# Sample queries ahead of sample keys at the head of a paged attention

**Trace summary.** How to read it: one execution, slowest core, us unless ns; L and a number is a source line. 1 busy time by engine, 2 the same in 40 slices (tenths; PEclk the granted TensorE clock), 3 DMA queues, 4 the chain that set the end, 5 groups by cost and what they waited for, 6 DMA issues and landing times.

```text
span 1009.2 us, 12482 instructions
## 1 busy us (share of the span) xinstructions
PE 925.3 (92%) x4255; PEld 505.0 (50%) x4255; DVE 372.9 (37%) x1799; ACT 159.9 (16%) x402; POOL 40.8 (4%) x61
## 2 busy tenths in 40 slices
PE   6999999999999989987999989775999999989997
PEld 5888888763444433433344333333674444444333
DVE  2143541022222222214597756788112221222113
ACT  2102001022000000002323220223313000000001
POOL 3000110000000000000000000000000000000000
PEclk9999999999999999999999998766899999999999
DMA  9912648029999999999679999998817989999992
GB/s 360 383 57 93 209 146 332 1 112 412 391 393 419 423 423 421 419 412 392 242 255 342 403 335 400 411 410 350 347 41 277 418 319 422 425 421 418 421 417 77
DMA packets 62783, 326.75 MB, mean 324 GB/s; under 512 B 6188, under 2 KB 6412, under 8 KB 51832
## 3 DMA queue, kind: packets, MB, share of 16 engines
q1 hardware_dynamic: 57392, 312.56, 77.3%
q0 software_dynamic: 4432, 11.10, 3.5%
q10 hardware_dynamic: 896, 2.30, 0.6%
HBM read 323.10 MB, written 6.52 MB: 327 GB/s over the span
## 4 chain that ended last, share of the span: by engine, by line
PE 72%; DMA 13%; DVE 9%; SPq 3%; issue 2%; ACT 2%; ACTq 0%; DVEq 0%; POOLq 0%
PE bank L1202 16%; PE bank L1027 12%; DMA ring<-in_moe_w_gate 10%; PE bank L1234 8%; PE bank L1347 7%; PE bank L1081 6%; PE bank L1178 4%; DVE ring L1808 4%; PE bank L1498 3%; SPq L465 3%; PE bank L1462 2%; DMA h_rows<-arena 2%; PE bank L1364 2%; PE bank L1022 1%; PE bank L1323 1%
## 5 line engine op out<-in xcount | busy, mean ns | idle before, releaser
L1202 PE MATMUL bank<-ring,arena 128*64 128x512 f32 x1024 | 230.8, 604 | 17.0 <-DMA ring<-in_moe_w_gate 14.0
L1202 PEld LDWEIGHTS bank<-ring,arena 128*64 128x64 f32 x1024 | 76.7, 139 | 161.0 <-issue 159.6
L1027 PE MATMUL bank<-arena,ring 128*128 128x264 f32 x512 | 120.4, 393 | 0.1
L1234 PE MATMUL bank<-ring,arena 128*64 128x512 f32 x512 | 113.4, 595 | 2.0 <-ACT arena L761 2.0
L1808 DVE CUSTOM_DVE_ANT_0 ring<-ring,bank 128x128 f32<-128x128 f32 x512 | 110.8, 280 | 8.4 <-PE bank L1364 7.0
L1027 PEld LDWEIGHTS bank<-arena,ring 128*128 128x128 f32 x512 | 96.8, 192 | 16.4
L1712 DVE TENSOR_TENSOR xT<-xT,bank 128x264 f32<-128x264 f32 x128 | 54.2, 428 | 123.2 <-PE bank L1178 122.1
L1347 PE MATMUL bank<-ring,arena 128*128 128x512 f32 x192 | 93.1, 635 | 1.2 <-ACT arena L880 1.2
L1234 PEld LDWEIGHTS bank<-ring,arena 128*64 128x64 f32 x512 | 36.2, 137 | 67.6 <-issue 65.2
L1178 PE MATMUL bank<-arena 128*128 128x264 f32 x256 | 67.1, 399 | 1.8 <-ACT arena L766 1.7
L1347 PEld LDWEIGHTS bank<-ring,arena 128*128 128x128 f32 x192 | 37.2, 202 | 52.5 <-issue 49.5
(11 more groups left out here) (255 smaller groups left out, 787.8 us busy)
## 6 DMA issues: line engine op xcount, KB each, us to landing
ring<-in_moe_w_gate SPq DMA_DIRECT2D x32, 2048.0 KB, 21.2
ring<-in_moe_w_up SPq DMA_DIRECT2D x28, 2048.0 KB, 18.1
ring<-in_moe_w_down SPq DMA_DIRECT2D x28, 2048.0 KB, 16.4
ring<-in_cache_k SPq DMA_DIRECT2D x64, 512.0 KB, 9.1
ring<-in_cache_v SPq DMA_DIRECT2D x64, 512.0 KB, 7.6
ring<-in_a_w_in SPq DMA_DIRECT2D x7, 2048.0 KB, 34.4
ring<-in_a_w_out SPq DMA_DIRECT2D x4, 2048.0 KB, 7.9
ring<-in_moe_w_up SPq DMA_DIRECT2D x8, 1024.0 KB, 9.6
```

Of the source, the lines that this page charges most:

```text
L1027: return mm(bank[:, 0:T], slot(base + k // 2, 2)[:, k % 2, j * P:(j + 1) * P], hT[:, k, :], start=(k == 0), stop=(k == KT - 1))
L1202: last = mm(bank[64 * e:64 * e + 64, :], hg[:, int(odd), k, CAP * e:CAP * (e + 1)], slot(base + e, KT)[:, k, :], start=(k == 0), stop=(k = ...
L1234: last = mm(PB[4 + half][64 * e:64 * e + 64, :], heT[:, f, CAP * e:CAP * (e + 1)], slot(down[0] + e, FT)[:, f, 512 * half:512 * (half + 1) ...
```

**Starting point.**

| | before |
|---|---|
| median of 3 runs | 1012.71 us (1012.09 to 1016.75) |
| profiled execution, its own time | 1010.94 us |
| its span in the trace | 1009.2 us |
| TensorE matmul busy | 925.3 us (92%) |
| VectorE busy | 372.9 us (37%) |
| ScalarE busy | 159.9 us (16%) |
| HBM | 327 GB/s over the span |

**Reference program.**

```python
kv = rms_norm(x, norm_g) @ w_kv                     # shared_kv
k = kv[..., :hd].reshape(bsz, t_len, N_HEADS, HEAD_DIM)
k = partial_rope(rms_norm(k, k_g), pos)
...
q = (rms_norm(x, norm_g) @ w_q).reshape(bsz, t_len, N_HEADS, HEAD_DIM)   # moba_mixer
q = partial_rope(rms_norm(q, q_g), pos0 + jnp.arange(t_len, dtype=jnp.int32))
o = moba_attend(q, pos0, k_all, v_all)
return o.reshape(bsz, t_len, N_HEADS * HEAD_DIM) @ w_o
```

**Patch.** TensorE's sample keys are cut in two halves: the queries are summed between them, and the keys are summed after half of unit 0. The broadcast of the first queries now stands in the middle of unit 0. ScalarE squares the queries before it copies the keys' partial sums. VectorE reads page call 0 of sample 0 between the norms of queries and keys, and forms the own scores behind call 10. TensorE's spreading of the own scores moves from before unit 2 to behind it. No instruction is added or taken away.

```diff
             keep_parts(0, (PB[4], PB[5]))
+            square_samples(0, (PB[4], PB[5]))
             keep_parts(1, (PB[2], PB[3]))
-            square_samples(0, (PB[4], PB[5]))
             square_samples(1, (PB[2], PB[3]))
...
-            def sample_part(m, h, h_base, banks):
-
-                for half in range(2):
+            def sample_part(m, h, h_base, banks, halves=(0, 1)):
+
+                for half in halves:
...
-                last.then_inc(part_out, 1)
+                if halves[-1] == 1:
+                    last.then_inc(part_out, 1)
...
             sample_part(0, hq, 0, (PB[4], PB[5]))
-            sample_part(1, hk, KT, (PB[2], PB[3]))
+            sample_part(1, hk, KT, (PB[2], PB[3]), (0,))
             sample_sum(0, (PB[4], PB[5]))
+            sample_part(1, hk, KT, (PB[2], PB[3]), (1,))
+            project(0, first_half)
             sample_sum(1, (PB[2], PB[3]))
-            project(0, range(KT))
             pe.wait_ge(samp_made, 1)
             queries(0, 0)
             queries(0, 1)
+            project(0, second_half)
             project(1, range(KT))
             turn(0)
+            project(2, range(KT))
             pe.wait_ge(own_in, 1)
             mm(PB[5][:, 0:H * NS], ones[0:NS, :], ownx[0:NS, :, :].rearrange("p h s -> p (h s)"), start=True, stop=True)\
                 .then_inc(own_out, 1)
-            project(2, range(KT))
             turn(1)
             project(3, range(KT))
             pe.wait_ge(s_made, 3)
...
+            def own_scores():
+
+                dve.wait_ge(samp_made, 2)
+                link(v.tensor_tensor(prod[0:NS, :], q_s[0:NS, :], k_s[0:NS, :], ALU.mult))
+                link(v.tensor_reduce(own8[0:NS, :], prod[0:NS, :].rearrange("p (h d) -> p h d", h=H), AX.X, ALU.add))
+                v.tensor_tensor(ownx[0:NS], bc(own8[0:NS, :].unsqueeze(2), [NS, H, NS]),
+                                bc(ident[0:NS, 0:NS].unsqueeze(1), [NS, H, NS]), ALU.mult).then_inc(own_in, 1)
             norm_samples(0, (PB[4], PB[5]), q_s)
-            norm_samples(1, (PB[2], PB[3]), k_s)
-            dve.wait_ge(samp_made, 2)
-            link(v.tensor_tensor(prod[0:NS, :], q_s[0:NS, :], k_s[0:NS, :], ALU.mult))
-            link(v.tensor_reduce(own8[0:NS, :], prod[0:NS, :].rearrange("p (h d) -> p h d", h=H), AX.X, ALU.add))
-            v.tensor_tensor(ownx[0:NS], bc(own8[0:NS, :].unsqueeze(2), [NS, H, NS]),
-                            bc(ident[0:NS, 0:NS].unsqueeze(1), [NS, H, NS]), ALU.mult).then_inc(own_in, 1)
             for n in range(2 * NPAGE):
                 keys(0, n)
+                if n == 0:
+                    norm_samples(1, (PB[2], PB[3]), k_s)
+                elif n == 10:
+                    own_scores()
                 if (0, n) in NORM_AT:
                     norm_unit(NORM_AT[0, n])
```

**Predicted.** The prediction took TensorE to bound the attention's head, with no idle time to fill; 1012.71 us plus a 1.7 us wait for the own scores gave about 1014.4 us, between 1010.5 and 1018.0.

**After the run.** Run time stayed within half a per cent, up by 0.33%.

The change makes the kernel slightly slower: 1014.36 us median (1009.6 to 1017.66) beside 1011.08 us (1005.4 to 1016.75) for the kernel before, a ratio of 1.0033 (time over the time before) with a 95% interval of 1.002 to 1.0046, or 3.3 us. The span of the profiled execution is 1013.1 us.

The account below looks back on a forecast made before the run.

Parts of the forecast that it names:

- TensorE bounds the head: Head of the attention: TensorE is busy throughout 500 to 510 us, so VectorE's first page starting near 494 gains nothing.
- The key norm slips: VectorE: the keys' sum, behind half a unit, ends near 493.0, so keys are normed at about 499.3 instead of 497.9.
- The own scores stand ready at about 514.8: Ahead of unit 3: TensorE ends unit 2 at about 513.1 and waits about 1.7 us for VectorE's own scores.
- All behind shifts by that: Behind unit 3, which sets sample 1's broadcast and the next page loads: everything moves 1.7 us later.
- The absolute time: Whole kernel: 1012.71 plus 1.7 gives about 1014.4 us.
- The strongest way to the other side: Own scores meet TensorE without a wait and earlier page loads ease the steps behind: some 1011 us; no separate chance given.

Follow-up runs that it names:

- wait of 1.37 us, clock stays at 1.00: The kernel before with only the own scores moved behind page call 10 and their matmul behind unit 2; 1011.53 us, ratio 1.0023 (1.0004 to 1.0041).

**Why the prediction was right, and where it was small.**

The main cause of the measured outcome is a new wait: TensorE, busy without a gap from 477 to 535 us in the kernel before, now stands idle for 2.17 us until VectorE has written the own scores (each sample's product of its query with its own key), and runs the next few microseconds at a lower granted clock. The wait stands ahead of unit 3, a unit being a block of 128 tokens x 512 outputs of the prompt's projection. With the own-score matmul moved behind unit 3, and the rest of the change left as it was, the loss fell from a ratio to the kernel before of 1.0033 (1.002 to 1.0046) to 1.0009 (0.9995 to 1.0024); with a wait of the same length (2.19 us) put into the kernel before, without the reordering of queries and keys, it was 1.0043 (1.0019 to 1.0068). The first two intervals overlap by a little, so the wait is shown by the two runs together, and a loss of a small part of the 3.3 us by other ways is not excluded.

- *TensorE bounds the head, so reading the first pages (of 128 cached keys each, which VectorE multiplies with a sample's query) early gains nothing.* Right. Sample 0's first page started 6.1 us earlier (494.38 instead of 500.50 us), but TensorE began to turn unit 0 at 505.54 us (505.43 before), and sample 1's pages wait for TensorE. Even without the wait the change took 1.0009 (0.9995 to 1.0024) of the time before.
- *The key norm slips, its sum being behind half a unit.* Right: the key norm's reciprocal started at 495.80 us (494.07 before), and the estimate had been 495.5.
- *The own scores stand ready at about 514.8, TensorE at 513.1, a wait of about 1.7 us.* Right in kind, a little small: 515.1 (514.90 plus 0.21), 513.0 and 2.17 us.
- *All behind shifts by that, 1.7 us.* This is the mis-sized term: sample 1's first page shifted by 3.8 us (20.24 instead of 16.47 us from turning unit 0) and the median by 3.3 us. The sum took the delay to be the wait and nothing else. Behind the wait the granted clock was 0.57 from 515.2 to 516.7 us and 0.75 up to 521 us, and unit 3 took 8.20 instead of 7.03 us, the transposes ahead of it 1.11 instead of 0.60: about 1.7 us together. With the wait filled by a quarter unit of extra matmuls, unit 3 was back at 7.03 us, but the first half of unit 4 then took 5.40 us instead of 3.70.
- *The absolute time.* 1014.4 was forecast and 1014.36 measured, but this agreement is partly chance: the kernel before was taken at 1012.71 us, from three runs, and came out at 1011.08 us over 20.
- *The strongest way to the other side, own scores in time and page loads that ease the steps behind, 1011 us instead of 1012.71, a ratio of 0.998.* The runs don't bear it out. With the wait out of TensorE's way the loss went, but no such gain came: the ratio was 1.0009 (0.9995 to 1.0024). With the own scores back ahead of unit 2, and the queries still first, the kernel took 1012.08 us, a ratio of 1.0023 (1.0004 to 1.0042): a 0.64 us wait stood ahead of turning unit 0, since unit 0's norm now came later on VectorE.

The Trainium skill, page "TensorE: Matmul & The Clock Gate", section "Part 1: The HAM clock gate", says that the clock has two levels and follows how busy the engine has lately been. The fall to 0.57 right behind the wait agrees with this. Why the clock fell to 0.72 and 0.79 in stretches counted as busy, no run here shows.

The next table sets the delays of each run against its time. Both delays are counted against the kernel before, from the start of turning unit 0: that of sample 1's first page, and that of a later point, the start of the matmuls of sample 0's values, which in the kernel before and in the changed one are

```profile
536.50 3.64 PE L1462 MATMUL bank<-ring,arena 128*32 128x512 f32 x32
```

```profile
540.39 3.64 PE L1465 MATMUL bank<-ring,arena 128*32 128x512 f32 x32
```

| run | delay of the page, us | delay of the values, us | time, ratio to before |
|---|---|---|---|
| no wait (own-score matmul behind unit 3) | -0.4 | -0.4 | 1.0009 (0.9995 to 1.0024) |
| queries first alone, no wait for the own scores, unit 4 slow | 0.0 | 1.7 | 1.0023 (1.0004 to 1.0042) |
| wait of 1.37 us, clock stays at 1.00 | 1.4 | 1.4 | 1.0023 (1.0004 to 1.0041) |
| wait filled by a quarter unit, 0.45 us left, unit 4 slow | 2.1 | 3.8 | 1.0036 (1.0013 to 1.006) |
| wait filled by half a unit | 3.3 | 3.3 | 1.0043 (1.0016 to 1.0071) |
| the change, wait of 2.17 us and low clock | 3.8 | 3.8 | 1.0033 (1.002 to 1.0046) |
| wait of 2.19 us and low clock, old order of queries and keys | 3.9 | 3.9 | 1.0043 (1.0019 to 1.0068) |

The delay at the later point goes with the time: up to 1.7 us in the three runs with ratios of 1.0009 to 1.0023, and 3.3 us or more in the four with 1.0033 to 1.0043. Within these two groups the intervals tell no order. The page alone would not have told it, since with the queries first alone it came on time; the 0.64 us ahead of turning unit 0 in that run stands in neither column.

What stays open is how the 3.3 us divide at the end between the wait and the clock. The traces show about 2.2 and 1.7 us at the place, but single executions of one kernel differ by some 10 us, and the run with the wait filled and unit 3 at full speed was not measurably faster than the change itself.

**What to carry to other kernels.**

Where one engine is busy without a gap, reordering the others had nothing to gain here, but it could lose: for each wait of the bounding engine, add up when its releaser will now be done, and let the engine meet that wait as late as its consumer allows. Here the own scores were wanted only after unit 3 (with their matmul behind it the ratio was 1.0009), and the matmul stood one unit too early for the new place of VectorE's part. The prediction priced the wait by its length, 1.7 us, and the page came 3.8 us late: slower matmuls behind a wait of TensorE, where the rows of a kernel show them, belong in the price.

**What was not expected of the hardware.**

With a wait of 1.37 us the granted clock stayed at 1.00 behind it. Behind the one of 2.17 us it was 0.57 (515.2 to 516.7 us), and the four transposes there took 1.11 us. Behind the one of 2.19 us it was 0.60 (516.7 to 521 us), but the four transposes right behind that wait still took 0.66 us. Unit 3 took 7.03 us in the first case and 8.20 and 8.73 us in the others. But the clock also fell where no such wait stood ahead: with the wait filled by a quarter unit it was 0.72 from 525 to 530 us, though TensorE had been idle for only 0.45 us at 515.7 us, and with the queries first alone it was 0.84 and 0.79 from 521 to 530 us, with an idle stretch of 0.64 us at 504 us. Nor does a later slow stretch need the change: the second half of unit 5, behind idle stretches of 1.01 and 0.82 us in all three, took 5.40 us from 542.97 us in the kernel before, 6.39 us in the changed one, and 3.70 us with only the own scores moved.
